# Merge stage of a DeltaNet and Hyena trunk: two groups of VectorE sums placed later in the stream

**Trace summary.** How to read it: one execution, slowest core, us unless ns; L and a number is a source line. 1 busy time by engine, 2 the same in 40 slices (tenths; PEclk the granted TensorE clock), 3 DMA queues, 4 the chain that set the end, 5 groups by cost and what they waited for, 6 DMA issues and landing times. The chain is left out here.

```text
span 4256.2 us, 74662 instructions
## 1 busy us (share of the span) xinstructions
PE 4082.1 (96%) x29523; PEld 2547.3 (60%) x29523; DVE 2786.3 (65%) x4228; ACT 1212.5 (28%) x2579; POOL 1894.2 (45%) x1498
## 2 busy tenths in 40 slices
PE   6999999999999999999998999989999997999998
PEld 3455544444444444444447888865656665888887
DVE  5667755442457868896726667657776776678776
ACT  4112211111211211112114555555555553010000
POOL 1322333333233343333329999935454554344432
PEclk8999999999999999999998999999999998999999
DMA  8233222223243342425247789747676877746542
GB/s 289 67 96 106 80 88 81 84 99 103 88 157 96 104 122 84 129 79 153 94 148 208 216 247 259 218 119 223 217 223 216 249 219 238 247 158 208 191 142 103
DMA packets 519333, 665.16 MB, mean 156 GB/s; under 512 B 122049, under 2 KB 412809, under 8 KB 508365
## 3 DMA queue, kind: packets, MB, share of 16 engines
q1 hardware_dynamic: 472090, 530.36, 40.7%
q0 software_dynamic: 26448, 104.86, 7.8%
q10 hardware_dynamic: 20450, 25.17, 1.7%
HBM read 442.75 MB, written 217.53 MB: 155 GB/s over the span
## 5 line engine op out<-in xcount | busy, mean ns | idle before, releaser
L1534 PE MATMUL proj_b<-shared_S,proj_tw 128*128 128x512 f32 x1920 | 848.1, 593 | 0.0
L1534 PEld LDWEIGHTS proj_b<-shared_S,proj_tw 128*128 128x128 f32 x1920 | 360.4, 190 | 432.6 <-issue 431.9
L1534 PE MATMUL proj_b<-shared_A,shared_wt 128*128 128x512 f32 x1280 | 577.4, 594 | 7.9 <-PEq L159 7.3
L863 POOL TENSOR_TENSOR proj_tw<-shared_wt 128x512 f32<-128x512 f32 x80 | 115.9, 1449 | 883.0 <-PE proj_b L1534 823.4
L1534 PEld LDWEIGHTS proj_b<-shared_A,shared_wt 128*128 128x128 f32 x1280 | 243.7, 191 | 312.4 <-issue 312.0
L1534 PE MATMUL proj_b<-shared_A,proj_tw 128*128 128x512 f32 x640 | 287.9, 592 | 3.6 <-DVE proj_u L1176 3.6
L1534 PE MATMUL proj_b<-shared_S,shared_wt 128*128 128x512 f32 x640 | 290.1, 596 | 0.0
L1079 ACT ACTIVATE proj_v<-proj_b 128x512 f32<-128x512 f32 x80 | 47.8, 597 | 662.4 <-PE proj_b L1534 662.4
L1171 DVE TENSOR_TENSOR proj_u<-proj_b,proj_u 128x512 f32<-128x512 f32 x80 | 55.2, 690 | 274.9 <-PE proj_b L1534 274.8
L1898 DVE SCALAR_TENSOR_TENSOR delta_la<-delta_kkq,bridge_region,delta_wm 128x256 f32<-128x256 f32 (+1 forms) x288 | 121.5, 463 | 169.3 <-PE delta_kkq L1998 169.1
L1534 PEld LDWEIGHTS proj_b<-shared_A,proj_tw 128*128 128x128 f32 x640 | 121.4, 190 | 157.4 <-issue 149.9
(11 more groups left out here) (409 smaller groups left out, 9131.0 us busy)
## 6 DMA issues: line engine op xcount, KB each, us to landing
shared_wt<-in_w_in_dram POOLq DMA_DIRECT2D x80, 1024.0 KB, 6.0
scratch_bounce_f<-tail_first SPq DMA_DIRECT2D x128, 256.0 KB, 4.4
bridge_region<-scratch_bounce_f SPq DMA_DIRECT2D x32, 1024.0 KB, 7.7
scratch_bounce_i<-fft_yi SPq DMA_DIRECT2D x64, 512.0 KB, 3.4
fft_second<-scratch_bounce_i SPq DMA_DIRECT2D x32, 1024.0 KB, 8.5
scratch_hy<-shared_hA SPq DMA_DIRECT2D x48, 512.0 KB, 2.6
delta_ring<-scratch_NV SPq DMA_DIRECT2D x96, 256.0 KB, 4.1
delta_ring<-scratch_KQ SPq DMA_DIRECT2D x88, 256.0 KB, 4.3
```

The costliest lines, as they stand in the source:

```text
L863: pool.tensor_tensor(T3, w[:, hi, second], w[:, lo, second], ALU.subtract).then_inc(combined, 1)
L1534: last = pe.matmul(bank[:, :], weights[:, k, :], aa[operand][:, k, :], start=(k == 0), stop=(k == KH - 1))
```

**Timings so far.**

| | before |
|---|---|
| median of 3 runs | 4253.23 us |
| profiled execution, its own time | 4258.11 us |
| its span | 4256.2 us |
| TensorE matmul busy | 4082.1 us (96%) |
| VectorE busy | 2786.3 us (65%) |
| GpSimd busy | 1894.2 us (45%) |
| chain that ended last: TensorE at L3227 and L3229 | 8% and 3% |

**Task.**

```python
def merge(p, o_a, o_b, lp):
    dt = p['g_a'].dtype
    y_a = o_a.astype(dt) @ lp['w_pa']
    y_b = o_b.astype(dt) @ lp['w_pb']
    m = jax.nn.sigmoid(p['g_a']) * y_a + jax.nn.sigmoid(p['g_b']) * y_b
    return m @ lp['w_out']
...
        x = x + gt_x * merge(px, ox, yx, lp)
...
    return rmsnorm(x, final_g)
```

**Change tried.** The fourth row sum of a unit (`row_mixes(U, (3,))`) leaves the end of `last_quarter` and stands behind U3 and the head scaling of the next unit. The second branch's four operand sums leave the third unit of a window (the first two there stood between U2 and U3, the other two at its end): the first two now stand at the end of the third unit, the other two at the end of the fourth, both behind the third quarter C11. What is computed is the same.

```diff
                 def row_mixes(U, ns):
+                    if U < 0 or place(U)[1] != 1:
+                        return
                     w, kind, G, j = place(U)
-                    if U < 0 or kind != 1:
-                        return
...
                     quarter(U, "C12", V, u4, V)
-                    row_mixes(U, (3,))
...
                     dve.tensor_tensor(u2, Y, u1, ALU.add).then_inc(dve_summed, 1)
-                    if r == 2:
-                        dve.wait_ge(y_in, 64 * (w + 1))
-                        for n in (0, 1):
-                            mix(ops[1], n, y_mixed, 4 * w)
                     multiplied_by(dve, U, "P7")
                     summed(dve, U, "U2")
                     dve.tensor_tensor(u3, Z, u2, ALU.add).then_inc(dve_summed, 1)
                     scale(prepared(U, 1))
+                    row_mixes(U - 1, (3,))
                     multiplied_by(dve, U, "P5")
...
                     row_mixes(U, (1, 2))
-                    if r == 2:
-                        for n in (2, 3):
+                    if r in (2, 3):
+                        dve.wait_ge(y_in, 64 * (w + 1))
+                        for n in (0, 1) if r == 2 else (2, 3):
                             mix(ops[1], n, y_mixed, 4 * w)
```

**After the run.** The kernel needs nearly the same time, 0.22% more.

| | before | after |
|---|---|---|
| median of all runs of this comparison | 4255.94 us (9 runs, 4253.11 to 4261.34) | 4264.6 us (9 runs, 4260.58 to 4271.59) |
| profiled execution, its own time | 4258.11 us | 4263.72 us |
| its span | 4256.2 us | 4261.9 us |
| the merge in it, first matmul to the end | 627.3 us (from 3628.9) | 633.4 us (from 3628.5) |
| TensorE busy in the merge | 598.73 us | 598.95 us |

The kernel became slower: the ratio is 1.0022, 95% interval 1.0013 to 1.003, which is 5.5 to 12.8 us. The two profiled executions differ by 5.7 us of span. Nothing ahead of the merge explains it, since the merge begins at about the same time in both. The merge is 6.1 us longer, and TensorE is busy equally long in it: it only stands more.

A forecast was written before the change was run, and what follows sets the result against it. TensorE was taken to bound the merge, stopping only where VectorE releases a bank late. Stops of 5.3 us removed against 3.3 us new made 2 us less: 4251 us, range 4245 to 4257.

The forecast's parts named there:

- The row's fourth sum leaves the path: Ahead of the running sums: moving this 1.19 us sum away removes stops of 0.91 us and an estimated 2.0 us.
- The two stops that the prediction named: TensorE's stops behind the row's fourth sum: 0.91 us in unit 20 and 2.0 us, put down to a unit 7.
- The second branch's sums give 2.4 us and cost 3.3 us: First three windows: third-unit stops of 2.4 us go; sums at the fourth unit's end cost 3.3 us back.
- just in time: Third running sum after the fourth unit: in time before at 3841.94, forecast some 1.1 us too late in three windows.
- The way to the other side: Both second-branch sums wait out 2.37 us additions, row sum delays fourth running sum: 3 us more per window, about 4260 us; slower 0.04.

**Why the prediction was wrong.**

The forecast was 4251 us, 2 us less than before, from two parts: the second branch's sums would give 2.4 us and take 3.3 us back, and the moved row sum would give 2.9 us and cost nothing. The kernel took 4264.6 us against 4255.94 us.

**The main cause.** The row's fourth sum, moved behind the third running sum of the next unit, costs the time. With that move alone the kernel took 4265.75 us, and with the other move, the second branch's operand sums, alone 4256.74 us, against 4253.63 us for the kernel before, run again beside both. In its new place the sum stands ahead of the fourth running sum and of the first quarter C22. In every second unit (the sixth and the eighth of a window among them) GpSimd starts its weight additions when P7 ends, and that is also what releases the third running sum; so a sum placed behind it begins while an addition of 2.4 us or more runs, and ends only after it. It took 2.41 to 2.57 us in the sixth unit of the four windows and 1.87 to 2.40 us in the eighth; in the seventh and ninth units, where GpSimd adds no weights at that time, the same moved sum took 0.41 or 0.42 us. Its mean over all 16 places rose from 704 to 1369 ns. VectorE is late from there on: in three windows TensorE stands 0.75 us in front of the sixth unit's P3 and 0.46 us in front of the seventh's transposes, and in all four it stands 2.10 us in front of the ninth's P1. That last stop comes because the next row sum of the eighth unit, the first of its row, now starts 0.72 us into GpSimd's third addition and takes 1.9 us. Before, the two started within 0.01 us of each other in three windows; the row sum was held up in one of them (2.63 us) and took 0.42 us in the other two. With GpSimd adding only 8 of 256 columns the moved sum took 417 ns, and the old and the new order were 0.4 us apart (4238.09 and 4238.47 us).

**"The row's fourth sum leaves the path" (2.9 us saved): the step that failed.** The two stops that the prediction named did go, 1.96 us in unit 7 and 0.91 us in unit 20 (counted from 0 through all windows). But the sum was counted only where it left, and its new place was given no price. With this move alone, TensorE's stops in the merge rose by 7.1 us: 1.21 us in each of three windows (3.6 us) and 2.1 us in each of four (8.4 us) came, and 1.96, 0.91 and one old stop of 2.02 us in the ninth unit of the third window went (4.9 us).

**"The second branch's sums give 2.4 us and cost 3.3 us": right.** The stops of the third unit were 0.79, 0.81 and 0.78 us, together 2.38 us, and went. The fifth unit's were forecast as 1.1 us in each of three windows and came as 1.20, 0.95 and 0.95 us, together 3.10 us. The two sums were forecast to take 5.7 us beside GpSimd and took 5.67 us. How close these two figures came is in part luck: the forecast worked neither out. Two sums of the 2.23 us that one of them took before would make 4.5 us, and the fifth unit's third running sum, which it called just in time, had 1.30 us of idle VectorE in front of it. This also shows that the facts for the other term were at hand: the prediction applied the wait for GpSimd to one moved sum and not to the other.

**The way to the other side, "the moved row sum delays the fourth running sum": in the main, this is what happened.** It was priced with 3 us more in each window and a time of about 4260 us, and tied to the second branch's sums waiting out full additions. The new stops behind the moved row sum were 3.3 us in each of three windows and 2.1 us in the fourth. They needed no such tie, and the chance of a slower kernel, 0.04, was far too low.

**What the sum of stops gives.** All stops of the merge rose by 5.9 us: 0.7 us from the second branch's sums, 7.1 us from the row sum, and about 2 us back. In the third window's last unit an operand sum of the first branch and a GpSimd addition started within 0.02 us of each other in both kernels. Before, the sum was the one held up (3.42 us) and TensorE stood 2.78 us; after, the addition was (3.45 us), the sum took 1.22 us and the stop was 0.57 us. The forecast left this stop as it was; that it shrank here is luck. The merge of the profiled execution is 6.1 us longer. The medians differ by 8.7 us, with an interval of 5.5 to 12.8 us; whether the other 2.6 us are more than scatter is open. In the six profiled executions the merge began anywhere between 3621.2 and 3630.8 us, though no run changed the work ahead of it. The last unit's luck can be part of it: with the row sum alone that stop kept its 2.78 us.

The Trainium skill, page "GPSIMD Engine Reference", section "1. Specifications", says that GpSimd's SBUF interfaces are shared with VectorE, with contention for VectorE instructions that have two SBUF inputs. The trace agrees: after the change the row sums, over two SBUF tensors, took up to 2.57 us instead of 0.42 us, while the additions with one input from a PSUM bank kept 0.42 us beside the same GpSimd work.

**What to carry to other kernels.**

An instruction that is moved off one critical place must be priced at its new place as carefully as at the old: what stands behind it in the engine's order, by when that is needed, and what other engines do at that moment. Two engines released by the same event (here the end of P7) met each time, in eight units of eight; so a place right behind that event is a poor one for work that the other engine can hold up. No run tried a third place for the row sum. A stop that depends on how two engines' work happens to fall can be better or worse in each window; its removal in one window is no gain until the following units have been followed as well.

**What the runs showed of the hardware that was not expected.**

A stop of TensorE can cost more than its length. In the run with the second branch's sums alone the stops of the merge were as long as before (15.8 and 15.5 us), but the merge was 2.5 us longer. The whole merge in one stretch, before (length, then busy us of PE, PEld, DVE, ACT, POOL; the last three columns are granted clock, DMA share and GB/s):

```profile
3628.90:4256.20 627.30, 598.73 (x2784) 522.03 (x2784) 449.85 (x880) 55.10 (x120) 253.57 (x104) 0.99 0.52 176
```

and with the second branch's sums alone, with two of its timeline's rows behind a stop:

```profile
3622.00:4251.80 629.80, 601.16 (x2784) 523.84 (x2784) 455.57 (x881) 54.76 (x120) 260.63 (x104) 0.98 0.51 175
...
3776.24 3.66 PE L3226 MATMUL mrg_b<-tail_fa,mrg_mops 128*128 128x256 f32 x8 [2.78 <-DVE tail_fan L3181]
...
4088.21 1.99 PE L3226 MATMUL mrg_b<-tail_fa,mrg_mops 128*128 128x256 f32 x8 [2.77 <-DVE tail_fan L3181]
```

For the same 2784 matmuls TensorE was busy 601.16 us instead of 598.73 us, at a granted clock of 0.98 instead of 0.99. After one stop of 2.78 us eight matmuls took 3.66 us; the granted clock from 3776.2 to 3779.9 us was 0.54, so most of them ran at the lower of the clock's two levels (1.2 GHz against 2.4 GHz). After another stop of 2.77 us they took 1.99 us, at a granted clock of 1.00. With this move alone such slow matmuls came behind three stops (2.92, 3.66 and 2.81 us), before behind one (3.15 us). With the row sum alone TensorE was busy 600.91 us. So about 2 us of a run hang on which of these stops the clock falls after; none of these runs shows what decides it.

When a VectorE sum over two SBUF tensors and a GpSimd addition started within 0.02 us of each other, one of them kept its length and the other was stretched, and it could be either: 0.42 us beside 2.64 us, 2.63 us beside 2.35 us, 1.22 us beside 3.45 us. So a near tie of two engines decided over a stop of about 2 us, in the kernel before as well.
